# Attention heads of a second transformer block: projections two tiles ahead, the next tile's row sums ahead of the rotary steps

**Profile.** One profiled execution on the slowest core, in us unless ns is written; L12 is line 12 of the kernel. 1 busy time (PEld: TensorE's weight loads), 2 busy tenths in 40 slices (PEclk: granted clock), 3 DMA queues, 4 the chain that ended last, 5 costly groups with the idle time before them and its releaser, 6 DMA issues. The chain is left out here.

```text
span 3892.8 us, 38177 instructions
## 1 busy us (share of the span) xinstructions
PE 3560.9 (91%) x16034; PEld 2698.4 (69%) x16034; DVE 2085.7 (54%) x2207; ACT 1560.5 (40%) x1546; POOL 587.2 (15%) x286
## 2 busy tenths in 40 slices
PE   6999889999998499999999998597998899999997
PEld 2466665358853388888888886574777787787786
DVE  1055543231221888989888897557783332331332
ACT  2010111221101377777777776336772221231221
POOL 0011110000000033343333332015100010010010
PEclk8998999999999799999999999798999999999998
DMA  5200002201223499999999998200101111111111
GB/s 194 62 17 17 14 9 102 88 23 48 87 108 113 157 377 383 389 385 386 385 385 386 383 390 298 86 28 1 44 1 44 49 49 44 49 49 44 44 49 65
DMA packets 316170, 567.45 MB, mean 146 GB/s; under 512 B 14828, under 2 KB 115168, under 8 KB 316000
## 3 DMA queue, kind: packets, MB, share of 16 engines
q1 hardware_dynamic: 311392, 548.24, 38.8%
q0 software_dynamic: 4608, 16.78, 1.7%
HBM read 539.81 MB, written 25.17 MB: 145 GB/s over the span
## 5 line engine op out<-in xcount | busy, mean ns | idle before, releaser
L1541 DVE TENSOR_TENSOR expert_w_low<-arena,expert_w_high 128x2048 fp32r<-128x2048 f32 x336 | 836.9, 2526 | 131.9 <-ACT expert_w_high L1534 131.7
L1534 ACT ACTIVATE expert_w_high<-arena 128x2048 fp32r<-128x2048 f32 x384 | 736.3, 1919 | 244.9 <-PE psum L409 202.4
L409 PE MATMUL psum<-expert_w_high,xsT_high 128*128 128x512 f32 x1024 | 404.1, 395 | 7.6 <-DVE xsT_low L1702 7.6
L409 PE MATMUL psum<-expert_w_low,xsT_high 128*128 128x512 f32 x1024 | 400.0, 391 | 0.0
L409 PE MATMUL psum<-expert_w_high,xsT_low 128*128 128x512 f32 x1024 | 399.4, 390 | 0.0
L2657 DVE TENSOR_TENSOR ffn_w_low<-arena,ffn_w_high 128x1024 fp32r<-128x1024 f32 x72 | 88.2, 1226 | 533.2 <-ACT ffn_w_high L2651 533.2
L1541 POOL TENSOR_TENSOR expert_w_low<-arena,expert_w_high 128x2048 fp32r<-128x2048 f32 x48 | 233.5, 4865 | 581.8 <-ACT expert_w_high L1534 581.8
L409 PE MATMUL psum<-h3T_high,ffn_w_high 128*128 128x512 f32 x768 | 301.6, 393 | 13.7 <-DVE arena L2756 7.3
L409 PE MATMUL psum<-h3T_high,ffn_w_low 128*128 128x512 f32 x768 | 301.0, 392 | 0.0
L409 PE MATMUL psum<-h3T_low,ffn_w_high 128*128 128x512 f32 x768 | 300.7, 392 | 0.0
L422 PE MATMUL psum<-ident,arena 128*128 128x128 f32 (+2 forms) x1328 | 189.4, 281 | 116.8 <-DVE arena L1461 37.7
(11 more groups left out here) (344 smaller groups left out, 6445.4 us busy)
## 6 DMA issues: line engine op xcount, KB each, us to landing
arena<-in_expert_w_gate SPq DMA_DIRECT2D x128, 1024.0 KB, 7.9
arena<-in_expert_w_up SPq DMA_DIRECT2D x128, 1024.0 KB, 8.0
arena<-in_expert_w_down SPq DMA_DIRECT2D x128, 1024.0 KB, 8.3
arena<-in_ada_w SPq DMA_DIRECT2D x12, 2048.0 KB, 10.3
arena<-in_w_up SPq DMA_DIRECT2D x48, 512.0 KB, 3.8
arena<-in_w_in SPq DMA_DIRECT2D x44, 512.0 KB, 3.9
arena<-in_w_down SPq DMA_DIRECT2D x24, 512.0 KB, 3.7
arena<-in_x SPq DMA_DIRECT2D x4, 1024.0 KB, 15.8
```

Of the source, the lines that this page charges most:

```text
L409: mm = pe.e.matmul(out, x, y, start=(first and n == 0 and k == 0), stop=(last and n == len(pairs) - 1 and k == 2))
L1534: act.e.activation(m.expert_w[n % CUTS].high, m.staged[n % 8], ACT.Copy).then_inc(*act.done("expert_high", n))
L1541: lane.e.tensor_tensor(m.expert_w[n % CUTS].low, m.staged[n % 8], m.expert_w[n % CUTS].high.bitcast(F32), ALU.subtract).then_inc(*lane.don ...
```

**Timings so far.**

| what | value |
|---|---|
| time, median of three (lowest to highest) | 3893.59 us (3893.45 to 3895.77) |
| the profiled execution | 3894.21 us, its span 3892.8 us |
| busy over the span | PE 91%, DVE 54%, ACT 40%, POOL 15% |
| mean granted TensorE clock over the span | 0.959 |
| granted clock, 2490 to 2499 us | 0.86 |
| granted clock, 2499 to 2509 and 2509 to 2519.5 us | 1.00 and 1.00 |
| granted clock, 2560 to 2570 us, and 2570 to 2583 us | 0.83 and 1.00 |
| starts of successive 512-column matmuls at clock 1.00 (2499.06, 2499.29) | 0.23 us apart |
| starts of successive 256-column matmuls (2496.30, 2496.42) | 0.12 us apart |
| starts of successive 512-column matmuls at the stage's start (2489.49, 2489.92) | 0.43 us apart |
| PE idle before the transposes of tiles, sum in 2499 to 2582 us | 6.8 us, ended by DVE L1968 |
| last `qk_out` (L1914), start | 2582.49 us |
| first LRU operation after it (ACT L2105), start | 2583.09 us |

**Reference program.**

```python
h = rms_norm(x, norm1_g[l])
z = h @ w_in[l]
q, k, v, xr, yr = jnp.split(z, splits, axis=-1)
q = rms_norm(q.reshape(B, S, N_HEADS, HEAD_DIM), q_norm_g[l])      # 8 heads of 64
k = rms_norm(k.reshape(B, S, N_KV_HEADS, HEAD_DIM), k_norm_g[l])   # 2 heads of 64
q = axial_rope(q, row, col) * (HEAD_DIM ** -0.5)
k = axial_rope(k, row, col)
```

**Change tried.** Tile t + 2 is projected ahead of the transposes of tile t (before: t + 1). The rotated tile has two buffers, and the sums have two places. VectorE takes the sums and the mean of tile t + 1 ahead of the rotary steps of tile t, and scales tile t + 1 behind them. ScalarE squares tile t + 1 and takes its root, and then copies out tile t - 1. The first LRU product stands ahead of the transposes of tile 6 (before: behind them). The query products wait for each of their two weight tiles by itself, and only the key and value products wait for the third.

```diff
@@ -62,8 +62,8 @@
 H2T, TOPK = 45056, 50176
 
 H1_HIGH, H1_LOW, X2, JUNK, FINAL_ROW, DIAG = 0, 24576, 32768, 40960, 43008, 44032
-WQ, WKV, QK, SQ, ROPED, R1, R2, GAIN, ROPE, VB = (32768, 40960, 45056, 45696, 46336, 46976, 47296, 47616, 48256,
-                                                   49792)
+WQ, WKV, QK, SQ, ROPED, R1, R2, GAIN, ROPE, VB = (32768, 40960, 45056, 45696, (46336, 50816), 46976, 47296, 47616,
+                                                   48256, 49792)
 QKT, LRU_RING, BLOCKS, LRU_OUT, LRU_W, LRU_TMP = 8192, 14336, 17408, 19456, 32768, 36864
 QK_HIGH, OATT, ATT, LRUT = 0, 19456, 0, 24576
 PROB, PROBT, VCUT, MIXED, FOLD = (5120, 6144, 7168, 18432), (14336, 32768, 36864), (13312, 23552), 49152, 49664
@@ -371,7 +371,7 @@
         self.wq_parts = self.split_tiles("wq", WQ, 2, DT // 2 * AW)
         self.wkv_parts = self.split("wkv", WKV, DT * 2 * KW)
         self.qkT, self.vb = by_tile(QKT, 5 * T, 5), by_tile(VB, TT * KW, TT)
-        self.qk, self.sq, self.roped = self.view(QK, 640), self.view(SQ, 640), self.view(ROPED, 640)
+        self.qk, self.sq, self.roped = self.view(QK, 640), self.view(SQ, 640), [self.view(at, 640) for at in ROPED]
         self.r1, self.r2 = self.view(R1, 320), self.view(R2, 320)
         self.lru_slots = [self.view(LRU_RING + 1024 * i, 1024) for i in range(3)]
         self.lru_w = [self.split(f"lru_w{i}", LRU_W + 2048 * i, 1024) for i in range(2)]
@@ -1869,26 +1869,34 @@
     def project(t):
         tok, b = slice(t * P, (t + 1) * P), 2 * (t % 2)
         pe.claim(b, 2)
+        pe.wait_ge(*at("h1_low", DT - 1))
+        for k in range(DT):
+            pe.wait_ge(*at("heads_w_low", k // 4))
+            products(pe, m.bank(b), [(m.h1T[:, k, tok], wq[k // 4][:, k % 4, :])], first=(k == 0), last=(k == DT - 1))
         pe.wait_ge(*at("heads_w_low", 2))
-        pe.wait_ge(*at("h1_low", DT - 1))
-        products(pe, m.bank(b), [(m.h1T[:, k, tok], wq[k // 4][:, k % 4, :]) for k in range(DT)])
         products(pe, m.bank(b + 1, 2 * KW), [(m.h1T[:, k, tok], wkv[:, k, :]) for k in range(DT)]
                  ).then_inc(*pe.done("heads_mm", t))
         pe.hold(b, 2, "heads_normed", t)
 
+
     project(0)
+    project(1)
     for t in range(TT):
-        if t + 1 < TT:
-            pe.wait_ge(*at("v_out", t + 1 - 2) if t >= 1 else at("h1_low", DT - 1))
-            project(t + 1)
+        if t + 2 < TT:
+            project(t + 2)
+        if t == TT - 2:
+            pe_lru_product(m, pe, 0)
         pe.claim(4, 2)
         pe.wait_ge(*at("roped", t))
-        turns(pe, m, [(m.bank(4, T)[:, i * P:(i + 1) * P], m.roped[:, i * P:(i + 1) * P]) for i in range(5)]
+        turns(pe, m, [(m.bank(4, T)[:, i * P:(i + 1) * P], m.roped[t % 2][:, i * P:(i + 1) * P]) for i in range(5)]
               ).then_inc(*pe.done("roped_turned", t))
         pe.hold(4, 2, "qk_out", t)
-        if t == TT - 2:
-            pe_lru_product(m, pe, 0)
     pe.end("second")
+
+
+def head_sums(m, t):
+
+    return m.small[:, 136 + 10 * (t % 2):146 + 10 * (t % 2)]
 
 
 def act_heads(m, act):
@@ -1900,7 +1908,12 @@
         act.wait_ge(*at("h1_low", DT - 1))
         act.wait_ge(*at("xb_stored", TT - 1))
         act.e.activation(part.high, m.staged[slot % 8], ACT.Copy).then_inc(*act.done("heads_w_high", n))
-    for t in range(TT):
+    def qk_out(t):
+        act.wait_ge(*at("roped_turned", t))
+        act.e.activation(m.qkT[:, :, t * P:(t + 1) * P], m.bank(4, 5 * P).rearrange("p (i t) -> p i t", i=5), ACT.Copy
+                         ).then_inc(*act.done("qk_out", t))
+
+    def squares(t):
         b = 2 * (t % 2)
         act.wait_ge(*at("heads_mm", t))
         if t:
@@ -1909,12 +1922,18 @@
             act.wait_ge(*at("heads_w_low", 2))
         act.e.activation(m.sq, m.bank(b, (QH + KVH) * HD), ACT.Square).then_inc(*act.done("heads_squares", t))
         act.e.activation(m.vb[:, t, :], m.bank(b + 1)[:, KW:2 * KW], ACT.Copy).then_inc(*act.done("v_out", t))
-        act_root(act, m, m.small[:, 136:146], "heads", t)
-        act.wait_ge(*at("roped_turned", t))
-        act.e.activation(m.qkT[:, :, t * P:(t + 1) * P], m.bank(4, 5 * P).rearrange("p (i t) -> p i t", i=5), ACT.Copy
-                         ).then_inc(*act.done("qk_out", t))
+
+    squares(0)
+    act_root(act, m, head_sums(m, 0), "heads", 0)
+    for t in range(TT):
+        if t + 1 < TT:
+            squares(t + 1)
+            act_root(act, m, head_sums(m, t + 1), "heads", t + 1)
+        if t:
+            qk_out(t - 1)
         if t in (3, 4):
             act_lru_weight(m, act, t - 3)
+    qk_out(TT - 1)
     act.end("second")
 
 
@@ -1932,28 +1951,33 @@
     by_head = lambda ap: ap.rearrange("p (h c) -> p h c", c=HD)
     parts = lambda ap: ap.rearrange("p (h a s c) -> p h a s c", a=2, s=2, c=HD // 4)
     flat = lambda ap: ap.rearrange("p (h a c) -> p h a c", a=2, c=HD // 4)
-    paired = m.roped[:, 0:AW].rearrange("p (i s a z c) -> p s i a z c", s=2, a=2, z=2, c=HD // 4)
-    keys = m.roped[:, AW:AW + KW].rearrange("p (s a z c) -> p s a z c", a=2, z=2, c=HD // 4)
     queries = lambda ap: ap[:, 0:QH, :].rearrange("p (s i) c -> p s i c", s=2)
-    sums = m.small[:, 136:146]
-    for t in range(TT):
-        b = 2 * (t % 2)
+
+    def mean(t):
+        sums = head_sums(m, t)
         dve.wait_ge(*at("heads_squares", t))
         dve.wait_ge(*dve.turn)
         dve.e.tensor_reduce(sums, by_head(m.sq), AX.X, ALU.add).then_inc(*dve.done("heads_sums", t))
         dve.wait_ge(*dve.turn)
         dve_mean(dve, sums, HD, "heads", t)
+
+    def normed(t):
+        sums = head_sums(m, t)
         dve_inverse(dve, m, sums, "heads", t)
         dve.wait_ge(*at("v_out", t))
         dve.wait_ge(*dve.turn)
-        dve.e.tensor_tensor(by_head(m.qk), by_head(m.bank(b, n_heads * HD)),
+        dve.e.tensor_tensor(by_head(m.qk), by_head(m.bank(2 * (t % 2), n_heads * HD)),
                             sums.rearrange("p (h a) -> p h a", a=1).broadcast_to([P, n_heads, HD]), ALU.mult
                             ).then_inc(*dve.done("heads_normed", t))
         dve.wait_ge(*dve.turn)
         dve.e.tensor_tensor(m.qk, m.qk, m.gain_row, ALU.mult).then_inc(*dve.done("heads_gained", t))
+
+    def rope(t):
         table = m.rope[:, t * HD:(t + 1) * HD].rearrange("p (f a c) -> p f a c", f=2, a=2)
-        if t:
-            dve.wait_ge(*at("roped_turned", t - 1))
+        paired = m.roped[t % 2][:, 0:AW].rearrange("p (i s a z c) -> p s i a z c", s=2, a=2, z=2, c=HD // 4)
+        keys = m.roped[t % 2][:, AW:AW + KW].rearrange("p (s a z c) -> p s a z c", a=2, z=2, c=HD // 4)
+        if t >= 2:
+            dve.wait_ge(*at("roped_turned", t - 2))
         for a in range(2):
             angle = lambda f: table[:, f, a, :].rearrange("p (o c) -> p o c", o=1).broadcast_to([P, n_heads, HD // 4])
             lo, hi = parts(m.qk)[:, :, a, 0, :], parts(m.qk)[:, :, a, 1, :]
@@ -1968,6 +1992,16 @@
                 dve.e.tensor_tensor(keys[:, :, a, z, :], t1[:, QH:, :], t2[:, QH:, :], op
                                     ).then_inc(*dve.done("roped_keys", t, a, z))
         m.ev.values["roped", (t,)] = dve.turn
+
+
+    mean(0)
+    normed(0)
+    for t in range(TT):
+        if t + 1 < TT:
+            mean(t + 1)
+        rope(t)
+        if t + 1 < TT:
+            normed(t + 1)
     dve.end("second")
```

**Estimate beforehand.** A loop of engines bounds the heads stage before, TensorE after: from 2484.4, 81.4 plus 1.9 us ends near 2567.7, against 2582.2. Of 12.5 to 14.2 us saved it took 13.2: 3880.4 us, range 3876.5 to 3886.

**After the run.** Change in run time: -0.32%.

With the change the kernel takes 3881.52 us (median of eight runs, 3879.53 to 3883.65) against 3893.52 us before (median of eight, 3891.57 to 3895.77): 12.0 us less, a ratio of 0.9968 with a 95% interval of 0.9958 to 0.9978, so 0.32% faster. The profiled execution took 3880.11 us, its span 3878.7 us, at a mean granted clock of 0.960.

The account below looks back on a forecast made before the run.

Parts of the forecast that it names:

- a loop of engines: Heads stage: transposes, ScalarE copy, next squares, VectorE's tile, next transposes set a 10.3 us pitch; the change breaks this.
- TensorE becomes the limit: Heads stage after the change: TensorE's 8.8 us a tile exceeds VectorE's 7.5, so TensorE should run without a gap.
- The early start: Start of the heads stage: first product waits for one low weight part, not three, near 2484.4 instead of 2488.93; 4.5 us.
- strongest rival: Heads stage or those behind: denser work lowers the granted clock for over 30 us, ending near 3897 us; no separate chance.
- the slow start: Start of TensorE's heads stage: the start at low clock stays and adds 1.9 us to the full-clock sum.
- the dip of the clock to 0.83: One 10 us stretch of the heads stage before: whether it stays decides between 12.5 and 14.2 us gained.
- this sum: TensorE's heads stage: 8 x 8.8 + 11.0 for the LRU product = 81.4 us, plus 1.9 for the slow start.
- the last rotation: End of the heads stage: it comes about 0.3 us later than the LRU product.
- the case that came: Heads stage with the clock's dip gone: 14.2 us saved, the upper end of 12.5 to 14.2.

**Why the prediction was right, and which terms were off.**

**What sets the time.** The prediction said that a loop of engines set the pitch: transposes of a tile, its copy on ScalarE, the next squares, VectorE's whole tile, the next transposes. The rows bear this out: in the kernel before, TensorE waited for VectorE's rotation ahead of the transposes of five tiles, 6.8 us in all, and now it waits 1.0 us in the whole stage. The main cause of the 12.0 us is that this loop is broken while the first LRU product fills TensorE's time at its end, and the smaller one that the stage starts earlier. From the first cast of the weights to the last copy of a turned tile the stage went from 102.29 to 90.73 us. With the new orders alone and the old weight waits it was 94.14 us, and the kernel took 7.05 us less than before; with the single weight waits alone it was 98.29 us, and the kernel took 3.0 us less.

**Why both orders are needed.** With TensorE's new order alone the kernel took 40.8 us more than before, and with ScalarE's and VectorE's alone 54.9 us more. Projecting further ahead is of no use while the squares stand behind the copy: the projection then waits 3.87 to 5.61 us for its PSUM pair. Taking the next sums first is of no use either while their projection is not yet done: the transposes then wait 6 to 8 us for the rotation. Neither half carries a share of the gain. The prediction said how the parts fit together, but not that each of them alone does harm.

**TensorE becomes the limit.** The prediction gave TensorE 8.8 us a tile and VectorE 7.5, so TensorE should run without a gap. The mean pitch of the squares became 8.8 us, and all waits inside the stage sum to 1.0 us. The Trainium skill, "Trainium Architecture — The Big Picture", section "Inside one NeuronCore", says that the engines have instruction streams of their own and meet only at semaphores; the trace agrees: with the same matmuls, and the waits for semaphores in other places, TensorE's idle time inside the stage went from 6.8 to 1.0 us.

**The early start.** The prediction gave it 4.5 us; the first product came 4.35 us earlier against the first cast. Its strongest rival, a clock that falls under denser work so that the time ends near 3897 us, did not come: the mean granted clock was 0.960 against 0.959 before.

**What was off.** The prediction let TensorE take 83.3 us from its first product to the end of the last transposes (eight tiles of 8.8 us, 11.0 for the LRU product, 1.9 for the slow start), and weighed a gain of 12.5 against 14.2 us depending on whether the dip of the clock to 0.83 stays. The dip did go: the clock was 1.00 from 2490 us to the stage's end. Yet the stage lost 11.56 us, not 14.2, since TensorE took 86.0 us (2482.89 to 2568.44, and 0.5 for the last transposes). The step that failed is this sum, by four terms:

- The start at low clock was said to stay. It grew: products stood 0.43 us apart for 5.0 us (2482.89 to about 2487.9) instead of 3.6 us (2488.93 to about 2492.5), some 0.5 us more than the 1.9 us put down for it.
- A tile was put at 8.8 us, but the prediction's own 24 x 0.23 + 24 x 0.12 + 0.5 makes 8.9, and 8.9 us is what the undisturbed tiles with transposes took. Over eight tiles that is 0.8 us.
- One tile took 9.42 us, 0.5 more than the ones before it. TensorE waited 0.23 us in it, for a PSUM pair that VectorE had not yet scaled.
- At the end 0.3 us was put down for the last rotation. But the last transposes need the PSUM pair that ScalarE's copy of tile 6 still reads (2567.68, 0.70 us long). They start 1.51 us behind those of tile 6 instead of 0.5: TensorE's wait for this pair (`pe.claim(4, 2)`) was left out of the sum. VectorE's rotation ended at 2567.65, 0.79 us before they started.

So TensorE's sum was 2.7 us short. The time landed 1.1 us above the forecast of 3880.4 partly by luck: the forecast took 13.2 us and not the 14.2 us of the case that came, and the medians fell 0.4 us more than the stage. Two terms that the prediction did not name worked inside the old loop: ScalarE's casts of LRU weights stood between a copy and the next squares at two tiles, and VectorE was held up there by GpSimd. The old pitch was 9.7 us in undisturbed tiles, 10.7 with the first cast, 11.5 with the second cast and GpSimd, 10.6 with GpSimd alone, and 10.5 in the tile of the clock's dip. The loop was thus only 0.8 us a tile longer than TensorE's 8.9 where nothing else came in.

**Two further parts.** The LRU product ahead of the transposes of tile 6 belongs to the mechanism: put back behind them, the pitch stayed 8.8 us, but the transposes of tile 6 waited 5.56 us, the stage was 97.54 us and the kernel 5.0 us under before instead of 12.0. From the first product to the last copy only 0.4 us was then saved, against 7.2 with the whole change. The second rotated buffer acts only at the last tile: with one buffer the pitch stayed 8.8 us, the stage was 94.53 us, and the kernel 6.2 us under before.

**What to carry to other kernels.**

Where a resource loop runs through several engines, write down for each engine what stands ahead of the instruction that releases the next tile; if the loop is longer than the busiest engine's work, breaking it can take all orders together, as here, and a part of them alone can cost more than the whole brings (here 40.8 and 54.9 us against 12.0). The last tiles have no later tile to hide behind, so keep a piece of independent work for them, and count the buffers that the last step claims. After the loop is broken, sum the busiest engine at the clock that the rows show, with the slow start as measured.

**What the runs showed of the hardware.**

**The clock follows the waits.** Ahead of the stage TensorE is idle for 11.56 us in the kernel before and for 7.21 in the one after, and its matmuls of 512 columns then start 0.43 us apart (the level of 1.2 GHz), later 0.23 (2.4 GHz). The Trainium skill, "TensorE: Matmul & The Clock Gate", section "Wait — 56ns, not 53.3ns?", has 426.7 ns for this size at the low clock and 215.7 ns at the high one. The trace agrees at the low clock; at the high one the products here stood 0.23 us apart, so the measurement decides. In the kernels with TensorE's order alone and with ScalarE's and VectorE's orders alone, every wait (3.87 to 8.98 us inside the stage) was followed by matmuls 0.43 us apart, with windows at 0.50 to 0.75 there, while with the whole change, where the waits are at most 0.8 us, no window of the stage from 2490 us on was under 1.00. Waits of 2.4 us did either: in the kernel before, the one ahead of 2548.22 us left the clock at 1.00, and the one ahead of 2559.73 us was followed by a window at 0.83. In the kernel before with the single weight waits a wait of 2.44 us was followed by such a stretch too (0.83 from 2540 to 2550 us), and one of 1.57 us was not.

**GpSimd holds up VectorE for a whole instruction.** The timelines of GpSimd and VectorE after show a rotary step on 32 columns that takes 2.39 us, where the other calls of its line take 0.18:

```profile
2541.41 2.41 POOL L2232 TENSOR_TENSOR lru_first_w_low<-arena,lru_first_w_high 128x1024 fp32r<-128x1024 f32 x1 [7.00 <-ACT lru_first_w_high L2126]
2541.48 2.39 DVE L1992 TENSOR_TENSOR arena<-arena 128x32 f32<-128x32 f32 x1
```

It ends at 2543.87, just behind GpSimd's 2543.82. The same happened at 2532.07 (2.38 us). Before, GpSimd's instruction (2.39 us from 2550.72) left the reduction at 2551.27 at its usual 0.82 us, and the tensor_scalar on ten columns at 2552.12 then took 1.02 us instead of 0.17 and ended with it:

```profile
2550.72 2.39 POOL L2198 TENSOR_TENSOR lru_first_w_low<-arena,lru_first_w_high 128x1024 fp32r<-128x1024 f32 x1 [9.13 <-ACT lru_first_w_high L2092]
2551.27 0.82 DVE L1943 TENSOR_REDUCE small<-arena 128x10 f32<-128x640 f32 x1 [3.20 <-ACT arena L1910]
2552.12 1.02 DVE L427 TENSOR_SCALAR small<-small 128x10 f32<-128x10 f32 x1
```

The Trainium skill, "SBUF — State Buffer", section "SBUF: two separate sides", calls the port pair of the two engines an exclusive lock, which a VectorE operation needs if it has two SBUF inputs or runs in a two-port mode, and which is held for the whole instruction. The trace agrees, with 2.2 us lost at each of the two steps after. VectorE had 1.4 us a tile to spare, so little of it reached TensorE: the 0.23 us wait at 2547.02 follows the second one. That this wait comes from it is read from the order of the rows; no run took GpSimd's part away.
